# Sums of weight blocks in a feed-forward loop: accumulating DMAs from GpSimd in place of VectorE additions

## The chip, the core and the metric

The kernel runs on one core of one Trainium2 chip. The core has a matrix engine (TensorE, PE), a vector engine (VectorE, DVE), a scalar engine (ScalarE, ACT), GpSimd (POOL), and SyncE (SP), which here only issues DMAs. Each engine takes its own instructions in order; they are tied together by semaphores. The metric is the time of one execution on the device in microseconds, the median of several; lower is better.

## The reference, cut to what matters

A transformer of two layers (`DEPTH = 2`, width 1024) for 512 tokens `x` and 256 context tokens `ctx`. Both layers have an attention, pooling and convolution mixer, and then the feed-forward part on which this case turns. `D_FF` is 2816, that is 22 tiles of 128.

```
def dwconv3(u, w):
    up = jnp.pad(u, ((0, 0), (1, 1), (0, 0)))
    return up[:, :-2] * w[0] + up[:, 1:-1] * w[1] + up[:, 2:] * w[2]

def conv_ffn(h, w_up, w_conv, w_down):
    g, u = jnp.split(h @ w_up, 2, axis=-1)
    return (jax.nn.silu(dwconv3(g, w_conv)) * u) @ w_down
...
    x = x + g2x * conv_ffn(rmsnorm(x, norm2_g[i]) * (1 + sc2x) + sh2x, *ffn_w)
    if i < DEPTH - 1:
        ctx = ctx + g2c * conv_ffn(rmsnorm(ctx, norm2_g[i]) * (1 + sc2c) + sh2c, *ffn_w)
```

The first layer thus works on 768 tokens (512 and 256), the second on 512. Everything is float32.

## The kernel before

**Precision.** The operands of TensorE are of type float32r. To keep the accuracy of float32, each operand x is split in two: ACT copies it to that type (`hi`), DVE subtracts the copy (`lo = x - hi`), and a product is three matmuls (hi hi, hi lo, lo hi). For a block of weights these are `block_hi` (L1503, ACT, counts the semaphore `fw_hi`) and `block_lo` (L2138, DVE, counts `fw_lo`). Both write to a ring of six places of 512 columns, `fw`.

**Units.** The 22 feed-forward tiles go in 11 pairs. The first pair's up projection is done as ordinary products (`up_first`). The other ten pairs are ten units per layer (`Unit(d, i)`, loops over `i` with `d` 0 and 1; the last two units stand outside the loop). On PE a unit is `pair(un, 0)` for the gate weights G, `down` for the down projection of the pair before (weights D), and `pair(un, 1)` for the up weights U (L1163). In the last unit `pair(un, 1)` stands before `down`.

**Block products.** A pair of tiles is computed by a scheme in which the weights are cut in a 2 x 2 arrangement of blocks and seven block products replace eight. The weight matrix of a pair is loaded by SP as two pieces of 512 KB: x = (a11, a12), y = (a22, a21), each block 128 x 512. They lie in `w_raw` (two tiles) or in `fraw_x` and `fraw_y`, in turn. Products 0, 1 and 5 use a11, a22 and a12 as loaded. For the others sums of blocks are needed, and DVE makes them in place (`weight_sum`, L2148), in four steps k = 0 to 3:

a22 += a21, a21 += a11, a11 += a22, a12 += a11.

Step 0 may start when the blocks of a11 and a22 as loaded have been split (`fw_lo` at `op + 1`), step 3 when the block of a12 as loaded has been split (`op + 4`). Each step waits for the one before through `fw_sum`, 80 counts a layer: 20 sets of four. ACT waits for `fw_sum` before it copies block 2 (the third sum) and block 6 (the fourth, L1560, L1588, L1617, L1638).

**Hand-overs around them.** In a PSUM slot two products are added up with a copy taken between them: ACT's `snapshot` (L1546, tiles `gbuf` and `ubuf`), after products 0, 2 and 4, and DVE's `add_part` (L2238). PE waits for the first snapshot before product 2, for the second before product 4, and for `add_part` part 0 (semaphore `c22`) before product 6. DVE's `value` (L2261) forms silu(g) u, ACT's `inner_hi` and DVE's `inner_lo` split it; they are the input of `down`. DVE's `down_part` (L1794) adds the result of `down` to `X`. In the first layer DVE also has `ada_ff` (L1683), products of a vector with columns of a later layer's modulation weights.

**Queues.** The order on each engine is written out by hand in its block of the program. At the end of a unit ACT has: block 6 of U, block 0 of the next G, snapshot, block 1, snapshot, block 2 (waits for the third sum), `inner_hi(1)`, block 3, block 5, `inner_hi(0)`, and, in the next unit, the first snapshot. SP loads the next weights as `fw_lo` reaches the last block of a buffer. POOL has no work in the feed-forward part, except that before it, it sums `hi` and `lo` of the activations (`whole`, L748).

Of the kernel before, what the change touches and what calls it, by code (L numbers as in the profile page):

```python
# [155 lines left out]
def build(nc, dram):  # L156
# [211 lines left out]
    class Unit:  # L368
# [826 lines left out]
    def _(act):  # L1195
# [66 lines left out]
        for L in range(DEPTH):  # L1262
# [293 lines left out]
            def unit(un):  # L1556
# [111 lines left out]
    def _(dve):  # L1668
# [135 lines left out]
        for L in range(DEPTH):  # L1804
# [400 lines left out]
            for t in range(2):  # L2205
# [78 lines left out]
            def unit(un):  # L2284
# [222 lines left out]
```

## Time and profile before

| | |
|---|---|
| time, median of 3 runs | 1591.15 us (1591.05 to 1593.48) |
| the profiled execution's own time | 1591.39 us, span 1589.6 us |
| DVE busy | 1280.8 us (81%) |
| ACT busy | 660.6 us (42%) |
| POOL busy | 110.3 us (7%) |
| mean granted clock of TensorE | 0.96 |
| DMA | 156.69 MB, all issued by SP, 27% of the time of 16 engines |

The first layer's units run from about 400 to 850 us of the span and take some 50 us each; the second layer's run from about 1198 to 1560 us and take some 37 us each. The unit shown for the first layer is that from 553 to 603 us, for the second that from 1275 to 1313 us. In the answers a line such as "start, length, engine, line, operation, out<-in" is one instruction, or several in a row with "x2"; in brackets stands how long the engine was idle before it and what ended that. "SPq" is SP's queue.

### The profile page before, as it was taken

The page shows a single profiled execution, that of the slowest core. Times are in us where ns is not written, and L with a number is a line of the kernel's source. Part 1 is how long each engine was busy: PE and PEld are TensorE (multiplying, and loading weights), DVE is VectorE, ACT ScalarE, POOL GpSimd, SP SyncE. Part 2 cuts the span into 40 slices and gives each one's busy share as a digit, 9 for nine tenths or more (in the row PEclk, how much of TensorE's full clock was granted, in tenths as well). Part 3 has the DMA queues.
Part 4 walks back from the last instruction along what each step waited for, and adds up shares of the span by engine and source line. Part 5 has one row for each costly group of instructions (what it writes and reads, how often), then busy time and mean ns, then how long its engine had stood idle before and what let it go on. Part 6 is the DMA issues. An engine that isn't in the chain of part 4 may idle for free.

```text
span 1589.6 us, 23072 instructions
## 1 busy us (share of the span) xinstructions
PE 1424.9 (90%) x8432; PEld 1279.3 (80%) x8432; DVE 1280.8 (81%) x2039; ACT 660.6 (42%) x1121; POOL 110.3 (7%) x149
## 2 busy tenths in 40 slices
PE   6999899983899999999999889989978888888897
PEld 4788798872888888898889778779967887888786
DVE  5498887789988988888888797787587788777786
ACT  4344764333333333433333244565334444444442
POOL 0025400030000000000000001500020000000000
PEclk9999999996999999999999999999988999999999
DMA  9641012312324232333223322100212222222222
GB/s 388 249 133 54 1 54 102 124 40 93 119 80 146 106 135 85 110 135 116 106 80 146 115 70 93 54 27 27 81 53 79 81 79 79 79 89 95 81 78 80
DMA packets 42420, 156.69 MB, mean 99 GB/s; under 512 B 5104, under 2 KB 6512, under 8 KB 41200
## 3 DMA queue, kind: packets, MB, share of 16 engines
q1 hardware_dynamic: 42352, 155.77, 27.3%
q8 instruction: 44, 0.72, 0.2%
q14 instruction: 24, 0.20, 0.0%
HBM read 153.66 MB, written 2.10 MB: 98 GB/s over the span
## 4 chain that ended last, share of the span: by engine, by line
PE 52%; DVE 26%; issue 10%; ACT 9%; DMA 2%; POOL 1%; DVEq 0%; SPq 0%; ACTq 0%; POOLq 0%
PE ps L829 21%; PE ps L1145 16%; ACT fw_hi L1505 4%; PE ps L767 4%; DVE fw_lo L2142 4%; PE ps L768 3%; PE ps L769 3%; DVE X L1794 2%; DVE ada_out L1683 2%; DVE tmp L1772 2%; DVE tmp L2185 1%; DVE w_raw L2154 1%; DVE H_lo L1781 1%; DMA ada_step<-in_w_step 1%; DVE w_lo L1672 1%
## 5 line engine op out<-in xcount | busy, mean ns | idle before, releaser
L1145 PE MATMUL ps<-H_hi,fw_hi 128*128 128x384 f32 (+1 forms) x640 | 210.0, 328 | 62.1 <-DVE gbuf L2245 36.8
L1794 DVE SCALAR_TENSOR_TENSOR X<-ps,mod,X 128x512 f32<-128x512 f32 (+1 forms) x296 | 179.4, 644 | 50.4 <-PE ps L829 28.6
L1145 PE MATMUL ps<-H_hi,fw_lo 128*128 128x384 f32 (+1 forms) x640 | 206.0, 322 | 0.0
L1145 PE MATMUL ps<-H_lo,fw_hi 128*128 128x384 f32 (+1 forms) x640 | 205.3, 321 | 0.0
L1145 PEld LDWEIGHTS ps<-H_hi,fw_hi 128*128 128x128 f32 x640 | 126.7, 198 | 76.8 <-DVE gbuf L2245 36.7
L1505 ACT ACTIVATE fw_hi<-w_raw 128x512 fp32r<-128x512 f32 (+1 forms) x152 | 109.5, 741 | 183.6 <-PE ps L829 100.0
L829 PE MATMUL ps<-inner_hi,fw_hi 128*128 128x512 f32 x480 | 175.5, 366 | 1.0 <-DVE X L1794 0.8
L829 PE MATMUL ps<-inner_lo,fw_hi 128*128 128x512 f32 x480 | 174.3, 363 | 0.0
L829 PE MATMUL ps<-inner_hi,fw_lo 128*128 128x512 f32 x480 | 172.6, 360 | 0.0
L2142 DVE TENSOR_TENSOR fw_lo<-w_raw,fw_hi 128x512 fp32r<-128x512 f32 (+1 forms) x152 | 125.5, 836 | 45.1 <-ACT fw_hi L1505 43.7
L1145 PE MATMUL ps<-u_hi,fw_hi 128*128 128x384 f32 (+1 forms) x320 | 103.9, 325 | 44.7 <-ACT gbuf L1551 39.5
L1683 DVE SCALAR_TENSOR_TENSOR ada_out<-ada_raw,cb 128x1024 f32<-128x1024 f32 x107 | 130.6, 1220 | 2.9 <-DVE ada_out L1683 0.5
L1145 PEld LDWEIGHTS ps<-H_hi,fw_lo 128*128 128x128 f32 x640 | 128.2, 200 | 0.0
L1145 PEld LDWEIGHTS ps<-H_lo,fw_hi 128*128 128x128 f32 x640 | 127.4, 199 | 0.7
L829 PE MATMUL ps<-H_hi,w_hi 128*128 128x512 f32 (+1 forms) x320 | 112.4, 351 | 12.9 <-DVE H_lo L1781 10.4
L829 PE MATMUL ps<-H_lo,w_hi 128*128 128x512 f32 (+1 forms) x320 | 109.2, 341 | 0.0
L829 PE MATMUL ps<-H_hi,w_lo 128*128 128x512 f32 (+1 forms) x320 | 109.1, 341 | 0.0
L829 PEld LDWEIGHTS ps<-inner_hi,fw_hi 128*128 128x128 f32 x480 | 94.5, 197 | 15.6 <-DVE X L1794 1.9
L829 PEld LDWEIGHTS ps<-inner_hi,fw_lo 128*128 128x128 f32 x480 | 93.0, 194 | 14.1
L829 PEld LDWEIGHTS ps<-inner_lo,fw_hi 128*128 128x128 f32 x480 | 93.7, 195 | 12.4
L1145 PEld LDWEIGHTS ps<-u_hi,fw_hi 128*128 128x128 f32 x320 | 63.1, 197 | 50.2 <-ACT gbuf L1551 38.8
L1505 ACT ACTIVATE fw_hi<-fraw_x 128x512 fp32r<-128x512 f32 (+1 forms) x84 | 57.6, 686 | 108.9 <-PE ps L829 60.3
(265 smaller groups left out, 3552.9 us busy)
## 6 DMA issues: line engine op xcount, KB each, us to landing
ada_raw<-in_w_ada SPq DMA_DIRECT2D x73, 512.0 KB, 3.5
w_raw<-in_w_ff SPq DMA_DIRECT2D x64, 512.0 KB, 4.2
w_raw<-in_w_main SPq DMA_DIRECT2D x54, 512.0 KB, 3.5
fraw_x<-in_w_ff SPq DMA_DIRECT2D x30, 512.0 KB, 3.5
fraw_y<-in_w_ff SPq DMA_DIRECT2D x30, 512.0 KB, 4.4
ada_step<-in_w_step SPq DMA_DIRECT2D x7, 2048.0 KB, 14.7
X<-in_x SPq DMA_DIRECT2D x2, 1024.0 KB, 7.0
cb<-in_cvec SPq DMA_DIRECT2D x2, 1024.0 KB, 7.3
```

Of the source, the lines that this page charges most:

```text
L767: pe.matmul(out, wh[wsl], xh[xsl], start=first, stop=False)
L768: pe.matmul(out, wh[wsl], xl[xsl], start=False, stop=False)
L769: return pe.matmul(out, wl[wsl], xh[xsl], start=False, stop=last)
L829: ins = pe.matmul(job.ps(a, b), ww[:, wsl], xx[:, xk, a:b], start=first and n == 0, stop=last and n == 2)
L1145: ins = pe.matmul(job.ps(o, o + hw), fw[wx][:, w + P * r:w + P * (r + 1)], operand(tx, b, r), start=b in (0, 1, 3, 5) and (r, n) == (0, 0) ...
L1505: act.activation(fw[0][:, 512 * at_block:512 * at_block + n], src, ACT.Copy).then_inc(fw_hi, 1)
L1672: dve.tensor_tensor(w_lo[c % 4][:], w_raw[c % 2][:], w_hi[c % 4][:].bitcast(F32), ALU.subtract).then_inc(chunk_lo, 1)
L1683: dve.scalar_tensor_tensor(ada_out[:], ada_raw[n % 2][:], 1.0, cb[n >= ADA_A2][:, s], ALU.mult, ALU.mult, accum_out=mod[L][:, s, bass.ds(c ...
L1772: dve.scalar_tensor_tensor(tmp[kk % 2][:, a:b], X[:, kk, a:b], amul[:, sg, kk:kk + 1], ss[:, a:b], ALU.mult, ALU.mult).then_inc(t_done[nn], 1)
L1781: dve.scalar_tensor_tensor(H[1][:, kk, a:b], tmp[kk % 2][:, a:b], mod[L][:, sg, m:m + 1], H[0][:, kk, a:b].bitcast(F32), ALU.add, ALU.subt ...
L1794: last = dve.scalar_tensor_tensor(xo, job.ps(a - o, b - o), mod[L][:, s, bass.ds(gate + m, 1)], xo, ALU.mult, ALU.add)
L2142: dve.tensor_tensor(fw[1][:, bs], src, fw[0][:, bs].bitcast(F32), ALU.subtract).then_inc(fw_lo, 1)
```

## The change

1. `weight_sum` is taken out of DVE's program, with its 80 calls a layer. At the end of a unit DVE's block 2 of the next G now stands ahead of `value(un, 1)`, where it stood behind it.
2. POOL gets a part after `whole`: for each set of weights four DMAs that add to their target (`accum_op=ALU.add`). The first adds a21 from the weights in HBM, not from SBUF, to a22; the second adds a11 to a21; both are issued together. The third waits for both, the fourth for the third and for `fw_lo` at `op + 4`.
3. `fw_sum` counts 16 for each DMA, so all waits for it are multiplied by 16.
4. On POOL the units are written out one after the other, without a loop; `self.last` in `Unit` is now true only for the last of them.

```
-            self.d, self.i, self.last = d, i, d == 1 and isinstance(i, int)
+            self.d, self.i, self.last = d, i, d == 1 and isinstance(i, int) and i == (FP - 3) // 2
...
+            def weight_sums(un, what, op, done):
+                x, y = un.raw(what)
+                a11, a12, a22, a21 = x[:, 0:512], x[:, 512:1024], y[:, 0:512], y[:, 512:1024]
+                n = 2 * (LOADS * L + 3 * un.d + un.load_n(what)) + 1 + 12 * un.i
+
+                def add(dst, src):
+                    pool.dma_start(dst, src, accum_op=ALU.add).then_inc(fw_sum, 16)
+                pool.wait_ge(fw_lo, FF_OPS * L + op + 1)
+                add(a22, dram["w_ff"][n][:, 512:1024])
+                add(a21, a11)
+                pool.wait_ge(fw_sum, 16 * (80 * L + done + 2))
+                add(a11, a22)
+                pool.wait_ge(fw_lo, FF_OPS * L + op + 4)
+                pool.wait_ge(fw_sum, 16 * (80 * L + done + 3))
+                add(a12, a11)
+
+            def unit(un):
+                weight_sums(un, "U", un.op(1, 0), un.at(8, 4))
+                if not un.last:
+                    weight_sums(un, "G next", un.at(14, 15), un.at(8, 8))
+            weight_sums(FIRST, "G", FIRST.op(0, 0), 0)
+            for i in range((FP - 1) // 2):
+                for d in range(2):
+                    unit(Unit(d, i))
...
-                act.wait_ge(fw_sum, 80 * L + un.at(8, 11))
+                act.wait_ge(fw_sum, 16 * (80 * L + un.at(8, 11)))
...
-            def weight_sum(x, y, op, done, k):
-                a11, a12, a22, a21 = x[:, 0:512], x[:, 512:1024], y[:, 0:512], y[:, 512:1024]
-                out, b = ((a22, a21), (a21, a11), (a11, a22), (a12, a11))[k]
-                dve.wait_ge(fw_lo, FF_OPS * L + op + (4 if k == 3 else 1))
-                if k:
-                    dve.wait_ge(fw_sum, 80 * L + done + k)
-                dve.tensor_tensor(out, out, b, ALU.add).then_inc(fw_sum, 1)
...
                 block_lo(0, x[:, 0:512], un.at(14, 15))
                 block_lo(1, y[:, 0:512], un.at(14, 16))
-                for g in range(2):
-                    weight_sum(x, y, un.at(14, 15), un.at(8, 8), g)
                 add_part(un, 1, 0)
-                weight_sum(x, y, un.at(14, 15), un.at(8, 8), 2)
+                block_lo(2, x[:, 0:512], un.at(14, 17))
                 value(un, 1)
-                block_lo(2, x[:, 0:512], un.at(14, 17))
                 add_part(un, 1, 1)
                 block_lo(3, y[:], un.at(14, 18))
                 add_part(un, 1, 2)
                 value(un, 0)
                 block_lo(5, x[:, 512:1024], un.at(14, 19))
                 inner_lo(1, un.at(2, 3), inner)
-                weight_sum(x, y, un.at(14, 15), un.at(8, 8), 3)
                 inner_lo(0, un.at(2, 4), inner)
```

DVE before, at the end of a unit of the first layer, from the split of block 1 of the next G (L2142). L2154 is a weight sum, L2244 to L2248 are `add_part`, L2267 is `value`; `tmp_102` is one of two buffers.

```order
L2154 TENSOR_TENSOR fraw_y<-fraw_y 128x512 [waits fw_lo]
L2153 REGISTER_ALU [waits fw_lo]
L2154 TENSOR_TENSOR fraw_y<-fraw_y,fraw_x 128x512 [waits fw_sum]
L2243 REGISTER_ALU
L2244 TENSOR_TENSOR ubuf<-ubuf,ps 128x384 [waits snap]
L2245 TENSOR_TENSOR ubuf<-ubuf,ps 128x384
L2153 REGISTER_ALU [waits fw_lo]
L2154 TENSOR_TENSOR fraw_x<-fraw_x,fraw_y 128x512 [waits fw_sum]
L2266 REGISTER_ALU [waits ff_silu0]
L2267 SCALAR_TENSOR_TENSOR ubuf<-tmp_102,ubuf 128x768 [waits c22]
L2140 REGISTER_ALU
L2142 TENSOR_TENSOR fw_lo<-fraw_x,fw_hi 128x512 [waits fw_hi]
```

DVE after, at the same place. The lines have moved: L2167 is `block_lo`, L2256 to L2260 are `add_part`, L2279 is `value`.

```order
L2167 TENSOR_TENSOR fw_lo<-fraw_y,fw_hi 128x512 [waits fw_hi]
L2255 REGISTER_ALU
L2256 TENSOR_TENSOR ubuf<-ubuf,ps 128x384 [waits snap]
L2257 TENSOR_TENSOR ubuf<-ubuf,ps 128x384
L2165 REGISTER_ALU
L2167 TENSOR_TENSOR fw_lo<-fraw_x,fw_hi 128x512 [waits fw_hi]
L2278 REGISTER_ALU [waits ff_silu0]
L2279 SCALAR_TENSOR_TENSOR ubuf<-tmp_102,ubuf 128x768 [waits c22]
L2260 TENSOR_TENSOR ubuf<-ubuf,ps 128x384 [waits prod]
L2165 REGISTER_ALU
L2167 TENSOR_TENSOR fw_lo<-fraw_y,fw_hi 128x1024 [waits fw_hi]
L2263 TENSOR_TENSOR ubuf<-ubuf,ps 128x384 [waits prod]
```

The three sums are gone, and the `block_lo` that waits for `fw_hi` of block 2 stands between `add_part` and `value`.

POOL after, from the second set of sums of the first layer on; before, POOL had nothing here. `w_raw_69` holds (a22, a21) and `w_raw_68` (a11, a12) of one set, `fraw_y` and `fraw_x` those of another; `in_w_ff` are the weights in HBM.

```order
L767 DMA w_raw_69<-in_w_ff 128x512 [waits fw_lo]
L767 DMA w_raw_69<-w_raw_68 128x512
L767 DMA w_raw_68<-w_raw_69 128x512 [waits fw_sum]
L767 DMA w_raw_68<-w_raw_68 128x512 [waits fw_sum,fw_lo]
L767 DMA fraw_y<-in_w_ff 128x512 [waits fw_lo]
L767 DMA fraw_y<-fraw_x 128x512
L767 DMA fraw_x<-fraw_y 128x512 [waits fw_sum]
L767 DMA fraw_x<-fraw_x 128x512 [waits fw_sum,fw_lo]
```

Each four rows are one set; the third waits for the first two, the fourth for the third and for DVE's blocks.

## Rows read from the trace of the kernel before

**Rows 1.** Page, part 1: busy us (share of span) and instructions.
```profile
PE 1424.9 (90%) x8432; PEld 1279.3 (80%) x8432; DVE 1280.8 (81%) x2039; ACT 660.6 (42%) x1121; POOL 110.3 (7%) x149
```

**Rows 2.** PE in order of time, first layer: start, length, line, operands, [idle before].
```profile
603.08 0.44 PE L1145 MATMUL ps<-u_hi,fw_hi 128*128 128x384 f32 x1 [0.67 <-ACT gbuf L1551]
```

**Rows 3.** PE in order of time, second layer.
```profile
1312.84 0.39 PE L1145 MATMUL ps<-u_hi,fw_hi 128*128 128x256 f32 x1 [1.56 <-ACT gbuf L1551]
```

**Rows 4.** Who waited for the weight sums of L2154: us in all, times.
```profile
  ACT fw_hi L1505: 115.4, 60
```

**Rows 5.** DVE in order of time, first layer, one unit.
```profile
568.85 0.69 DVE L2142 TENSOR_TENSOR fw_lo<-fraw_y,fw_hi 128x512 fp32r<-128x512 f32 x1
...
587.43 0.69 DVE L2142 TENSOR_TENSOR fw_lo<-fraw_x,fw_hi 128x512 fp32r<-128x512 f32 x1
...
591.18 1.50 DVE L2142 TENSOR_TENSOR fw_lo<-w_raw,fw_hi 128x512 fp32r<-128x512 f32 x2
...
595.67 0.69 DVE L2154 TENSOR_TENSOR w_raw<-w_raw,w_raw 128x512 f32<-128x512 f32 x1
596.28 0.95 DVE L2267 SCALAR_TENSOR_TENSOR ubuf<-tmp,ubuf 128x768 f32<-128x768 f32 x1
```

**Rows 6.** ACT in order of time, first layer, the same unit.
```profile
583.23 0.63 ACT L1505 ACTIVATE fw_hi<-fraw_x 128x512 fp32r<-128x512 f32 x1 [8.56 <-PE ps L829]
...
589.90 0.63 ACT L1505 ACTIVATE fw_hi<-fraw_x 128x512 fp32r<-128x512 f32 x1 [4.16 <-DVE fraw_x L2154]
...
596.39 0.64 ACT L1505 ACTIVATE fw_hi<-w_raw 128x512 fp32r<-128x512 f32 x1 [1.69 <-DVE w_raw L2154]
597.26 0.85 ACT L1515 ACTIVATE inner_hi<-ubuf 128x768 fp32r<-128x768 f32 x1 [0.23 <-DVE ubuf L2267]
```

**Rows 7.** ACT in order of time, second layer, one unit.
```profile
1301.87 0.63 ACT L1505 ACTIVATE fw_hi<-w_raw 128x512 fp32r<-128x512 f32 x1 [1.92 <-DVE w_raw L2154]
...
1307.28 0.63 ACT L1505 ACTIVATE fw_hi<-fraw_x 128x512 fp32r<-128x512 f32 x1 [1.60 <-DVE fraw_x L2154]
1307.89 0.63 ACT L1515 ACTIVATE inner_hi<-ubuf 128x512 fp32r<-128x512 f32 x1
...
1313.69 0.63 ACT L1505 ACTIVATE fw_hi<-fraw_x 128x512 fp32r<-128x512 f32 x1 [0.91 <-DVE fraw_x L2154]
```

**Rows 8.** DVE in order of time, second layer, the same unit.
```profile
1299.19 1.83 DVE L2142 TENSOR_TENSOR fw_lo<-w_raw,fw_hi 128x1024 fp32r<-128x1024 f32 x2 [0.26 <-ACT fw_hi L1505]
...
1303.84 0.69 DVE L2142 TENSOR_TENSOR fw_lo<-fraw_y,fw_hi 128x512 fp32r<-128x512 f32 x1
...
1311.77 0.68 DVE L2142 TENSOR_TENSOR fw_lo<-fraw_x,fw_hi 128x512 fp32r<-128x512 f32 x1
```

**Rows 9.** Page, part 6: DMA issues, KB each, median us to landing.
```profile
fraw_x<-in_w_ff SPq DMA_DIRECT2D x30, 512.0 KB, 3.5
fraw_y<-in_w_ff SPq DMA_DIRECT2D x30, 512.0 KB, 4.4
...
out_x<-X SPq DMA_DIRECT2D x8, 256.0 KB, 2.0
```

**Rows 10.** Stretches: busy of five engines, granted clock, DMA share, GB/s.
```profile
593.00:597.00 4.00, 4.00 (x23) 3.74 (x23) 3.36 (x6) 1.42 (x2) 0.00 (x0) 1.00 0.94 342
...
1305.00:1307.00 2.00, 1.78 (x15) 1.58 (x14) 1.97 (x5) 0.60 (x1) 0.00 (x0) 1.00 1.00 387
```

**Rows 11.** DVE, then ACT, in order of time: last unit of second layer.
```profile
1540.95 1.39 DVE L2142 TENSOR_TENSOR fw_lo<-w_raw,fw_hi 128x512 fp32r<-128x512 f32 x2
...
1546.32 0.63 ACT L1505 ACTIVATE fw_hi<-w_raw 128x512 fp32r<-128x512 f32 x1 [2.22 <-DVE w_raw L2154]
```

**Rows 12.** Stretches: length, busy of PE, granted clock, DMA share, GB/s.
```profile
389.00:390.00 1.00, 0.00 (x0) 0.87 0.76 242
...
399.00:400.00 1.00, 0.66 (x2) 0.50 0.82 336
402.00:403.00 1.00, 1.00 (x4) 0.50 0.00 0
```

More of the change, by code:

```diff
@@ L1535, in _ @@
                     freed_by(L, 1).ready(act)
-                    act.wait_ge(fw_sum, 80 * L + 3)
+                    act.wait_ge(fw_sum, 16 * (80 * L + 3))
                     block_hi(2, x[:, 0:512])
@@ L1559, in unit @@
                 snapshot(un, 0, 0)
-                act.wait_ge(fw_sum, 80 * L + un.at(8, 4))
+                act.wait_ge(fw_sum, 16 * (80 * L + un.at(8, 4)))
                 block_hi(un.block(0, 6), x[:, 512:1024])
@@ L1581, in unit @@
                 un.down_job(L, KD - 1).ready(act)
-                act.wait_ge(fw_sum, 80 * L + un.at(8, 7))
+                act.wait_ge(fw_sum, 16 * (80 * L + un.at(8, 7)))
                 block_hi(un.block(1, 2), x[:, 0:512])
@@ L1587, in unit @@
                 snapshot(un, 1, 0)
-                act.wait_ge(fw_sum, 80 * L + un.at(8, 8))
+                act.wait_ge(fw_sum, 16 * (80 * L + un.at(8, 8)))
                 block_hi(un.block(1, 6), x[:, 512:1024])
@@ L1616, in _ @@
             snapshot(un, 0, 0)
-            act.wait_ge(fw_sum, 80 * L + un.at(8, 4))
+            act.wait_ge(fw_sum, 16 * (80 * L + un.at(8, 4)))
             block_hi(un.block(0, 6), x[:, 512:1024])
@@ L1625, in _ @@
             snapshot(un, 0, 2)
-            act.wait_ge(fw_sum, 80 * L + un.at(8, 7))
+            act.wait_ge(fw_sum, 16 * (80 * L + un.at(8, 7)))
             block_hi(un.block(1, 2), x[:, 0:512])
@@ L1637, in _ @@
             snapshot(un, 1, 0)
-            act.wait_ge(fw_sum, 80 * L + un.at(8, 8))
+            act.wait_ge(fw_sum, 16 * (80 * L + un.at(8, 8)))
             block_hi(un.block(1, 6), x[:, 512:1024])
@@ L2212, in _ @@
                     block_lo(1, y[:, 0:512], 2)
-                    weight_sum(x, y, 1, 0, 0)
                 else:
-                    weight_sum(x, y, 1, 0, 2)
                     block_lo(2, x[:, 0:512], 3)
@@ L2222, in _ @@
                 u.last_read(dve.tensor_tensor(ubuf[:, t, 0:w], tmp[t][:, 0:w], u.ps(0, w), ALU.mult))
-                if t == 0:
-                    weight_sum(x, y, 1, 0, 1)
-                else:
+                if t == 1:
                     t_low(H[1][:, 0:4, hw:2 * hw], t3r, H[0][:, 0:4, hw:2 * hw], 5)
@@ L2230, in _ @@
                         inner_lo(tt, tt + 1, inner)
-                    weight_sum(x, y, 1, 0, 3)
             if L == 0:
@@ L2299, in unit @@
                 down_part(un.down_job(L, 0), 0)
-                weight_sum(x, y, un.op(1, 0), un.at(8, 4), 0)
                 gate_taps(un, 0)
-                weight_sum(x, y, un.op(1, 0), un.at(8, 4), 1)
                 for m in range(1, KD):
                     down_part(un.down_job(L, m), m)
-                    if m == 1:
-                        weight_sum(x, y, un.op(1, 0), un.at(8, 4), 2)
                     if m in (1, 3, 5):
@@ L2312, in unit @@
                 ada_ff(un, 4)
-                weight_sum(x, y, un.op(1, 0), un.at(8, 4), 3)
                 block_lo(un.block(1, 6), x[:, 512:1024], un.op(1, 5))
@@ L2344, in _ @@
             block_lo(un.block(1, 1), y[:, 0:512], un.op(1, 1))
-            weight_sum(x, y, un.op(1, 0), un.at(8, 4), 0)
             add_part(un, 0, 0)
-            for g in range(1, 3):
-                weight_sum(x, y, un.op(1, 0), un.at(8, 4), g)
             block_lo(un.block(1, 2), x[:, 0:512], un.op(1, 2))
@@ L2355, in _ @@
             gate_taps(un, 0)
-            weight_sum(x, y, un.op(1, 0), un.at(8, 4), 3)
             block_lo(un.block(1, 6), x[:, 512:1024], un.op(1, 5))
```

## Prediction

> **What bounds the kernel now.** I read the page's busy shares first, then who waited for whom, then the instructions in order of time of one middle unit in each layer. TensorE (PE) is busy 90% of the span [rows 1], and in the feed-forward loops it runs almost without a break, except at a few hand-overs in each unit. One is the hand-over that this change touches: PE stands at the third block product of the next pair until ScalarE (ACT) has taken a copy out of PSUM into `gbuf`. In the first layer that stop is 0.67 us and ends at 603.08 [rows 2]; in the second it is 1.56 us and ends at 1312.84 [rows 3]. So the loops have almost no slack at that place: what makes that copy later stops PE for as long.
>
> What makes the copy late is the weight sums. ACT stood still 115.4 us in all, 60 times, until a sum of VectorE (DVE) was done [rows 4]. The sums are short (0.69 us each) and form a chain. In the first layer's unit the fourth sum of the U weights ends right before ACT's copy of block six at 589.90, which waited 4.16 us for it; the third sum of the next G weights at 595.67, right before ACT's copy at 596.39 [rows 5, 6]. Behind the latter on ACT stands `inner_hi` (597.26), and behind that the copy that frees PE. In the second layer the same two copies are at 1301.87 and 1307.28, after waits of 1.92 and 1.60 us for DVE [rows 7].
>
> **What is removed.** 160 DVE additions (80 a layer) of 0.69 us go, 110 us of DVE's busy time. DVE is not what PE waits for in the down part of a unit, so little of it is worth time. One piece counts: three sums that stood before the first layer's blocks of U at 0.6 us pitch leave, so that the release of the fourth sum, the end of the block at 587.43 + 0.69 = 588.12 [rows 5], comes about 1.4 us sooner, at 586.7 (not the full 1.8, since ACT's copies there began only at 583.23 [rows 6]). In the second layer DVE waits for PE and ACT there, and I count no gain.
>
> **What is added.** 160 DMAs of 256 KB from GpSimd (POOL). Each reads its target as well as its source, and one in four takes its source from HBM, not from SBUF. They come as two together, then one that waits for both, then one that waits for the third and for three more blocks. The trace has no DMA issued by POOL and none that adds. The nearest rows: 256 KB stored takes 2.0 us from issue to landing, 512 KB loaded 3.5 us, and the second of two such loads in a row 4.4 us [rows 9]. An adding DMA of 256 KB moves two reads and a write, as much traffic as a plain one of 512 KB, so I take 3.5 us for a lone one (T), 5.5 us for two together (4.4 plus 1 us for the second issue and for loads beside them) and 3.5 us for the one behind: 9 us for the two rounds (R). Bounds: below 2.0 and 4.6 us (all as quick as the store); above T = 6 and R = 15, if adding or POOL's writing of descriptors costs as much again. In the first layer loads run across the same moment (DMA engines 94% busy from 593 to 597, against 100% for 2 us in the second [rows 10]): T = 4 and R = 10 there.
>
> The Trainium skill ("DMA: Bandwidth & Descriptors", section on the anatomy of a DMA on the GpSimd path) has a fit for such DMAs of about 2.0 us plus the bytes over 436 GB/s, which for 256 KB is 2.6 us, an estimate. No run here shows it yet. By it R would be about 5.8 us, and the total about 1,680, the quick rival below. It speaks of copying alone, and the rows here for loads are not below it; the sum goes by the rows.
>
> **First layer, one unit.** (a) Fourth sum of U: issued at 586.7, landed at 590.7; before, ACT's copy behind it began at 589.90. ACT's copy of block six slips by 0.8 us, and ACT works in order, so what follows slips too. (b) The sums of the next G weights are released by the end of two blocks at 591.18 + 1.50 = 592.68 [rows 5], now 593.5. Two rounds later it is 603.5, where the DVE sum was done at 595.67 + 0.69 = 596.36. (c) The DVE order also changes: the block behind the third sum now stands ahead of `value`. Before, `inner_hi` began 0.87 us after ACT's copy (596.39 to 597.26). Now ACT's copy (0.64), DVE's block (0.69) and `value` (0.95) come one after the other, 2.3 us. `inner_hi` begins at 605.8 in place of 597.26, 8.5 us late, and the way from there to PE's restart stays 5.8 us long. PE has only the blocks it did before to fill that with, so it stops 8.5 us longer. Nine units: 77 us.
>
> **Second layer, one unit.** Release of the fourth sum at 1299.19 + 1.83 = 1301.02 [rows 8], landed 1304.5, where ACT's copy began at 1301.87: 2.7 us. Release of the next set 1303.84 + 0.69 = 1304.53, now 1307.2; plus 9 is 1316.2; plus 2.05 (the same three steps at 512 columns) is 1318.3, in place of 1307.89 [rows 7]: 10.4 us. Nine units: 94 us. After PE's restart the fourth sum of G is also a DMA; ACT's copy behind it began at 1313.69 [rows 7], and would begin 3.5 us after the block that releases it, 1311.77 + 0.68 + 3.5 = 1315.95 [rows 8], 2.3 us late, of which about 1.2 is slack until PE's fifth block: 1.1 us, times nine, 10 us. In the first layer PE's blocks are half as long again and hide it.
>
> **Ends.** In the last unit the sums of U are released at 1540.95 + 1.39 = 1542.34 and ACT took the third at 1546.32 [rows 11]; with 9 us it is 1551.3, 5 us late, once a layer: 10 us. The second layer's first set has the same shape and costs some 4 us more. The U sums of ordinary units cost nothing: released at 568.85 + 0.69 = 569.54, needed at 583.23 [rows 6], 13.7 us for two rounds of 10. If R passed 13.7 this cover would be gone, and every us over it would cost a us. In the second layer the down part is two thirds as long, so the cover is about 10 us.
>
> **Clock.** In a long stop of PE before the loop the granted clock fell to 0.50, that is from 2.4 to 1.2 GHz (0.87 from 389 to 390, with PE idle), and was still 0.50 from 402 to 403, after PE had started again in the stretch from 399 to 400 [rows 12]. The new stops are 9 to 12 us. A few blocks at half speed cost at most some 2 us a unit, but part lies under waits for ACT. I take 1 us, times 18: 18 us (bounds 0 and 36).
>
> **Sum.** 77 + 94 + 10 + 14 + 18 = 213 us on the profiled execution's 1,591.39 us (span 1,589.6), which stands at the median of 1,591.15: 1,804 us. The same steps at the lower bound: 2.3 us a unit in the first layer and 4.5 in the second, 61 us, 1,652. At the upper: 15.5 and 22.5, and 4 to 5 us for the U sums that are no longer covered in the second layer, about 385 us, 1,980.
>
> **Rivals.** Quick DMAs (0.17): the added traffic costs next to nothing, a DMA takes 2.0 to 2.6 us, R is 4.6 to 5.8. For it: the 256 KB row; against it: the second read, and the loads alongside. 1,652 to 1,680.
> Slow DMAs (0.20): adding runs at half the rate or POOL needs microseconds to issue each. T = 5 to 6, R = 13 to 15. For it: nothing in the trace bounds it. Against it: the DMA engines stand idle between loads. 1,910 to 1,980.
> Faster (0.03): the sums land before ACT needs them, and DVE's relief is what counts. That decides only if two rounds take under 596.39 - 592.68 - 1.4 = 2.3 us in the first layer and about half that in the second, that is 1.2 us a DMA, under every row of [rows 9]. Its price is the 1.4 us that DVE is ahead in nine units: some 10 us less, 1,581.
> No change (0.02): DVE was only a stage of the wait, and PE's own products hide the rest. The stops of [rows 2, 3] speak against it.
> My forecast, T and R as above, has 0.58.
>
> **Numbers.** The time is that of the forecast, 1,804. The range takes in the upper part of the quick case and the lower part of the slow one: 1,665 to 1,950, which leaves out about half of the one and a third of the other, 0.15 in all. What a measurement of this kernel can tell from no change is about 0.2%, 3 us. Slower has 0.58 + 0.17 + 0.20 = 0.95, the same 0.02, faster 0.03.
>
> **What would show it.** PE's stop before the third block of each pair grows from about 1 us to about 9 and 12, ended by the `gbuf` copy; ahead of it ACT's copy of `w_raw` or `fraw_x` waits for a DMA for the third sum. DVE's busy time falls by 110 us. The landing times of POOL's DMAs give T and R directly. The prediction is wrong if POOL's DMAs land in less than 2 us, if DVE's stops and not ACT's hold PE, or if the granted clock falls through whole units, so that each block and not only the stop is longer.

## The result, and the profile after

The changed kernel takes 1847.55 us (median of 4 runs, 1846.15 to 1849.42), the kernel before, run beside it, 1592.32 us (4 runs). The ratio is 1.160, 95% interval [1.158, 1.162]: 16% slower. The forecast was 1,804 us, range 1,665 to 1,950; the mechanism was as forecast and the size a sixth too small (213 us forecast, 258 us between the two profiled spans).

The page of the changed kernel, parts 1, 3 and 4. It answers to [rows 1]: PE is busy 79% of the span in place of 90%, though its busy us grew by 32; DVE lost 97 us (110 were forecast: 160 additions at 0.69 us each; they overlapped their neighbours and took 0.61 us of DVE's time each). POOL's queue q0, which the kernel before did not use, holds 160 DMAs with 144 packets each (23040 / 160), and 20% of the chain that ended last is DMA.

```profile
PE 1457.2 (79%) x8432; PEld 1313.3 (71%) x8432; DVE 1183.6 (64%) x1879; ACT 659.4 (36%) x1121; POOL 249.9 (14%) x309
...
q0 software_dynamic: 23040, 41.95, 12.9%
...
PE 38%; DVE 22%; DMA 20%; issue 10%; ACT 8%; POOL 1%; DVEq 0%; SPq 0%; ACTq 0%
```

Part 5 of the same page: busy us and mean ns, then idle time ahead and what ended it.

```profile
L1170 PE MATMUL ps<-u_hi,fw_hi 128*128 128x384 f32 (+1 forms) x320 | 123.9, 387 | 241.4 <-ACT gbuf L1576 218.5
...
L1530 ACT ACTIVATE fw_hi<-w_raw 128x512 fp32r<-128x512 f32 (+1 forms) x152 | 109.3, 741 | 307.5 <-DMA w_raw<-w_raw 216.8
```

PE stood still 218.5 us for ACT's copy into `gbuf` (the stop of [rows 2, 3], 39.5 us in all before), and ACT 216.8 us for POOL's DMAs into `w_raw`, where it had waited for DVE [rows 4].

Part 6: KB each, then median us from issue to landing, to be held against [rows 9].

```profile
w_raw<-w_raw POOLq DMA_DIRECT2D x66, 256.0 KB, 3.2
...
w_raw<-in_w_ff POOLq DMA_DIRECT2D x22, 256.0 KB, 4.5
...
fraw_y<-fraw_x POOLq DMA_DIRECT2D x18, 256.0 KB, 5.7
```

A DMA that runs alone lands in 3.2 us (forecast for T: 3.5). The first two of a set, issued together, take 4.5 and 5.7 us in the median; these two figures mix sets with loads beside them and sets without, which the experiments take apart.

Now one unit of the first layer in order of time (start, length, engine, line, operands, idle before). It is the unit of [rows 5, 6], 40.02 us later.

```profile
626.01 0.69 DVE L2167 TENSOR_TENSOR fw_lo<-fraw_x,fw_hi 128x512 fp32r<-128x512 f32 x1
...
627.00 0.86 POOL L767 DMA_DIRECT2D fraw_x<-fraw_x  x1 [10.58 <-DVE fw_lo L2167]
...
630.25 0.64 ACT L1530 ACTIVATE fw_hi<-fraw_x 128x512 fp32r<-128x512 f32 x1 [4.49 <-DMA fraw_x<-fraw_x]
...
631.53 1.50 DVE L2167 TENSOR_TENSOR fw_lo<-w_raw,fw_hi 128x512 fp32r<-128x512 f32 x2
...
631.78 0.33 SPq L508 DMA_DIRECT2D fraw_x<-in_w_ff  x1
...
632.31 0.33 SPq L508 DMA_DIRECT2D fraw_y<-in_w_ff  x1
...
632.90 0.33 SPq L504 DMA_DIRECT2D ada_raw<-in_w_ada  x1
...
633.32 0.87 POOL L767 DMA_DIRECT2D w_raw<-in_w_ff  x1 [5.46 <-DVE fw_lo L2167]
...
633.86 1.22 POOL L767 DMA_DIRECT2D w_raw<-w_raw  x1
...
641.93 0.86 POOL L767 DMA_DIRECT2D w_raw<-w_raw  x1 [6.85 <-DMA w_raw<-w_raw]
...
645.17 0.63 ACT L1530 ACTIVATE fw_hi<-w_raw 128x512 fp32r<-128x512 f32 x1 [10.13 <-DMA w_raw<-w_raw]
...
646.44 0.95 DVE L2279 SCALAR_TENSOR_TENSOR ubuf<-tmp,ubuf 128x768 f32<-128x768 f32 x1
...
647.43 0.84 ACT L1540 ACTIVATE inner_hi<-ubuf 128x768 fp32r<-128x768 f32 x1 [1.63 <-DVE ubuf L2279]
...
652.72 0.47 ACT L1576 ACTIVATE gbuf<-ps 128x384 f32<-128x384 f32 x1
...
653.24 0.69 PE L1170 MATMUL ps<-u_hi,fw_hi 128*128 128x384 f32 x1 [10.49 <-ACT gbuf L1576]
```

Read it as a chain. The end of DVE's block (633.03) releases POOL at 633.32. The third DMA can start only when both of the first pair have landed: 8.6 us from first issue to third issue. ACT's copy follows 3.24 us later, at 645.17. So two rounds took 645.17 - 633.03 = 12.1 us. Then come DVE's block and `value`, 2.26 us to `inner_hi`, and PE starts again after a stop of 10.49 us. SP's loads go out 0.4 to 1.5 us ahead of POOL's pair: two ring loads (631.78, 632.31) and a load of modulation weights (632.90), 512 KB each. The matmuls right after the stop come every 0.32 us, those from 658.13 on every 0.17 us.

One unit of the second layer, the same chain. It starts with the two loads beside the pair; there are no modulation weights in this layer:

```profile
1457.79 0.86 SPq L508 DMA_DIRECT2D w_raw<-in_w_ff  x2
...
1458.23 0.69 DVE L2167 TENSOR_TENSOR fw_lo<-fraw_y,fw_hi 128x512 fp32r<-128x512 f32 x1
...
1459.22 0.87 POOL L767 DMA_DIRECT2D fraw_y<-in_w_ff  x1 [5.35 <-DVE fw_lo L2167]
...
1466.11 0.86 POOL L767 DMA_DIRECT2D fraw_x<-fraw_y  x1 [5.13 <-DMA fraw_y<-fraw_x]
...
1469.35 0.63 ACT L1530 ACTIVATE fw_hi<-fraw_x 128x512 fp32r<-128x512 f32 x1 [9.28 <-DMA fraw_x<-fraw_y]
...
1476.29 0.58 PE L1170 MATMUL ps<-u_hi,fw_hi 128*128 128x256 f32 x1 [10.80 <-ACT gbuf L1576]
...
1504.33 0.86 POOL L767 DMA_DIRECT2D fraw_x<-fraw_x  x1 [7.10 <-DVE fw_lo L2167]
...
1507.59 0.63 ACT L1530 ACTIVATE fw_hi<-fraw_x 128x512 fp32r<-128x512 f32 x1 [4.62 <-DMA fraw_x<-fraw_x]
...
1509.06 0.39 PE L1170 MATMUL ps<-H_hi,fw_hi 128*128 128x256 f32 x1 [2.84 <-ACT ubuf L1576]
```

Two rounds: 1469.35 - 1458.92 = 10.4 us, with 6.9 in the first. The last three rows show a second stop that the prediction did not name: the fourth sum of U holds ACT's copy of block six, behind which stands the copy of PSUM into `ubuf`, and PE waits 2.84 us for that. The stretches around these stops (length, busy of PE, PEld, DVE, ACT, POOL, granted clock, DMA share, GB/s):

```profile
653.00:656.00 3.00, 2.76 (x9) 2.76 (x10) 1.27 (x2) 0.19 (x1) 0.69 (x1) 0.50 0.48 87
...
658.00:662.00 4.00, 4.00 (x25) 4.00 (x24) 2.95 (x5) 0.95 (x2) 0.00 (x0) 1.00 0.19 50
...
1472.00:1480.00 8.00, 3.71 (x17) 3.71 (x18) 4.05 (x6) 2.88 (x6) 0.86 (x1) 0.50 0.18 33
```

After both stops PE starts at 0.50 of its clock (1.2 in place of 2.4 GHz); in the first layer's unit it is at 1.00 in the stretch from 658 on.

### The profile page after: what moved, and what is told of

It reads as the page before. It is cut to its first block, busy times and chain, and to the rows that moved or that the text cites. A ratio compares the mean times of both kernels' runs of the same rounds, so it can differ in the third digit from the quotient of the medians.

```text
span 1847.6 us, 23012 instructions
## 1 busy us (share of the span) xinstructions
PE 1457.2 (79%) x8432; PEld 1313.3 (71%) x8432; DVE 1183.6 (64%) x1879; ACT 659.4 (36%) x1121; POOL 249.9 (14%) x309
## 3 DMA queue, kind: packets, MB, share of 16 engines
q0 software_dynamic: 23040, 41.95, 12.9%
## 4 chain that ended last, share of the span: by engine, by line
PE 38%; DVE 22%; DMA 20%; issue 10%; ACT 8%; POOL 1%; DVEq 0%; SPq 0%; ACTq 0%
PE ps L854 15%; PE ps L1170 9%; DMA w_raw<-w_raw 9%; ACT fw_hi L1530 4%; DVE fw_lo L2167 4%; DMA fraw_y<-fraw_x 4%; PE ps L792 3%; PE ps L794 3%; PE ps L793 3%; DVE X L1819 2%; DMA fraw_x<-fraw_y 2%; DVE tmp L2202 2%; DMA fraw_x<-fraw_x 2%; DVE ada_out L1708 2%; DVE tmp L1797 1%
## 5 line engine op out<-in xcount | busy, mean ns | idle before, releaser
L1170 PE MATMUL ps<-u_hi,fw_hi 128*128 128x384 f32 (+1 forms) x320 | 123.9, 387 | 241.4 <-ACT gbuf L1576 218.5
L2167 DVE TENSOR_TENSOR fw_lo<-w_raw,fw_hi 128x512 fp32r<-128x512 f32 (+1 forms) x152 | 125.6, 836 | 216.1 <-ACT fw_hi L1530 215.5
L1170 PEld LDWEIGHTS ps<-u_hi,fw_hi 128*128 128x128 f32 x320 | 79.5, 248 | 247.9 <-ACT gbuf L1576 180.4
L1530 ACT ACTIVATE fw_hi<-w_raw 128x512 fp32r<-128x512 f32 (+1 forms) x152 | 109.3, 741 | 307.5 <-DMA w_raw<-w_raw 216.8
L2167 DVE TENSOR_TENSOR fw_lo<-fraw_x,fw_hi 128x512 fp32r<-128x512 f32 (+1 forms) x84 | 64.2, 764 | 157.5 <-ACT fw_hi L1530 157.5
L1170 PE MATMUL ps<-u_lo,fw_hi 128*128 128x384 f32 (+1 forms) x320 | 119.4, 373 | 0.0
L1170 PE MATMUL ps<-u_hi,fw_lo 128*128 128x384 f32 (+1 forms) x320 | 118.0, 369 | 0.0
```

What stands on the lines that cost most here:

```text
L1170: ins = pe.matmul(job.ps(o, o + hw), fw[wx][:, w + P * r:w + P * (r + 1)], operand(tx, b, r), start=b in (0, 1, 3, 5) and (r, n) == (0, 0) ...
L1530: act.activation(fw[0][:, 512 * at_block:512 * at_block + n], src, ACT.Copy).then_inc(fw_hi, 1)
L2167: dve.tensor_tensor(fw[1][:, bs], src, fw[0][:, bs].bitcast(F32), ALU.subtract).then_inc(fw_lo, 1)
```

## The experiments

The table has the mean period of the nine ordinary units of each layer (from the start of a unit's first `gbuf` copy to that of the next), the interval between the layers (from the last such copy of the first layer's units to the first of the second's, with the last unit and the mixer in it), and the end (from the last unit's copy to the end of the span). It is worked out from the starts of the 60 `gbuf` copies in each trace; the time is the median of the runs (for e7_plain of a single one).

| kernel | time us | layer 1 unit | layer 2 unit | between | end |
|---|---|---|---|---|---|
| before | 1592.3 | 51.2 | 37.9 | 338.4 | 51.2 |
| after | 1847.6 | 63.0 | 51.7 | 353.0 | 62.1 |
| e1_u_only | 1604.4 | 50.7 | 37.9 | 348.5 | 58.5 |
| e2_g_only | 1772.3 | 60.8 | 46.8 | 344.5 | 55.4 |
| e3_fourth | 1644.6 | 53.3 | 41.0 | 338.6 | 56.5 |
| e4_u_pool_alu | 1593.8 | 51.4 | 37.6 | 340.1 | 52.7 |
| e5_order | 1819.7 | 61.1 | 50.1 | 354.2 | 62.3 |
| e6_late_load | 1811.3 | 59.5 | 50.3 | 354.4 | 62.4 |
| e7_plain | 1770.9 | 58.8 | 48.3 | 348.0 | 58.0 |
| e8_u_nine | 1587.9 | 50.7 | 37.7 | 339.5 | 51.2 |
| e9_order_late | 1779.1 | 58.1 | 48.9 | 353.9 | 61.2 |

So of the 258 us of the changed kernel, 107 stand in the first layer's nine units, 124 in the second's, 14.6 between, 10.9 at the end and 1.4 ahead of the first unit.

**e1 to e3: which sums cost.** Each leaves part of the sums to DVE, in the order of the kernel before, and gives the others to POOL's DMAs. "U" are the sums of a unit's U weights, "Gn" those of the next pair's G, "first" the very first set. The code is cut to the one line in which the three differ.

```
 # which sums (0 to 3 of a set) are POOL's DMAs; the rest are DVE's additions
 # (in the changed kernel all of them are; the DMAs' sums get a semaphore of their own here)
+POOL_SUMS = {"first": [],           "U": [0, 1, 2],    "Gn": []}           # e1
+POOL_SUMS = {"first": [0, 1, 2],    "U": [],           "Gn": [0, 1, 2]}    # e2
+POOL_SUMS = {"first": [3],          "U": [3],          "Gn": [3]}          # e3
```

> Only the first three sums of each U set are GpSimd DMAs (30 of 80 sums a layer, 60 in all); the fourth sum and all G sums stay VectorE additions in their old places. Theory (a sum costs what its two rounds exceed the cover of the down part, 13.7 us in the first layer and about 10 in the second, against 8.6 to 9.3 us measured for U sets in the changed kernel): these cost nothing, 1580 to 1595 us, at best some 10 us faster since VectorE is 1.4 us ahead in the first layer. Rival (the traffic or GpSimd's issues slow the kernel wherever they stand): 60 of 160 DMAs, so about 3/8 of the loss of 255 us, 1690.

Measured: 1604.44 us, ratio 1.0075 [1.0056, 1.0095]. A miss by 9 us, and the table shows where: no ordinary unit is longer, but the interval with the first layer's last unit is (+10.2) and so is the end (+7.3). In the last unit of the second layer of e1_u_only POOL, then ACT:

```profile
1549.19 0.87 POOL L789 DMA_DIRECT2D w_raw<-in_w_ff  x1 [21.45 <-DVE fw_lo L2195]
...
1556.22 0.86 POOL L789 DMA_DIRECT2D w_raw<-w_raw  x1 [5.28 <-DMA w_raw<-w_raw]
```

```profile
1559.44 0.63 ACT L1558 ACTIVATE fw_hi<-w_raw 128x512 fp32r<-128x512 f32 x1 [8.80 <-DMA w_raw<-w_raw]
```

ACT waits 8.80 us for the set, where it waited 2.22 in [rows 11]. No down part stands between release and need there.

> Only the first three sums of each G set are DMAs; the order on VectorE is the old one (value before the split of block 2). Theory: this is where nearly all of the loss stands. First layer release plus R of 12.1 us plus 0.87 us gives an inner_hi 8.4 us late, plus 2 us at the lower clock; second layer with R of 10.2 us 7.6 us late plus 1: together about 175 us and 4 for the second layer's first set, 1770 us (1750 to 1790). Rival (loss shared by number of DMAs): 1680 to 1690.

Measured: 1772.34 us, ratio 1.1131 [1.111, 1.1152], as expected. With 60 of the 160 DMAs it has 181 of the 255 us.

> Only the fourth sum of each set is a DMA, all other sums are VectorE's. Theory: with 3.5 us from release to landing, ScalarE's copy of block 6 of U slips by 1.7 us in the first layer, of which about 1.1 reaches TensorE's restart, and 2.7 us plus 1.1 us for the G set in the second layer: 9 x 1.1 + 9 x 3.8 = 44 us, 1635 us (1620 to 1650). Rival (fourth sums are hidden, since TensorE has four blocks queued): under 1600.

Measured: 1644.63 us, ratio 1.0334 [1.0312, 1.0356], within the range, 10 us above its middle. A unit grows by 2.2 us in the first layer and 3.2 in the second. ACT's copy of block six is 1.5 us later there in the mean of the first layer's units (1.7 expected) and 2.7 in the second's (2.7 expected). So the slip came out as expected, but what it costs PE did not: in the first layer all of it and more reached the unit's length (1.1 us expected), in the second less than expected (3.2 of 3.8), and 5.3 us at the end were not in the sum. That the total fits within 10 us is in part luck.

The three add up to 12.9 + 180.8 + 53.1 = 247 us. They have the order on DVE of the kernel before, so this is to be held against the changed kernel in that order, e5_order below, which is 227 us slower than the kernel before, and not against the changed kernel's 255 us. Taken apart, the three parts cost 20 us more than together: some of their waits cover each other.

**e4: the same sums added by POOL itself.** U's sums 0 to 2, no DMA, each waiting for the one before; the first takes a21 from SBUF. All else is on DVE in the order of the kernel before. The edit at its core:

```
-pool.dma_start(dst, src, accum_op=ALU.add).then_inc(fw_sum, 16)
+pool.tensor_tensor(dst, dst, src, ALU.add).then_inc(fw_sum, 16)
```

> As in the first run the three first sums of each U set leave VectorE, but GpSimd adds them itself (three additions one behind the other) in place of DMAs. GpSimd's additions of 128 x 1536 took 3.4 to 3.7 us, so about 1.2 us each here, 4 us in all, under the cover. Theory (U sums are covered, VectorE's relief is worth up to 1.4 us in nine units): 1578 to 1592. Rival (GpSimd and VectorE hinder each other on SBUF operands): 1592 to 1610.

Measured: 1593.76 us, ratio 1.0007 [0.9997, 1.0018]: no change, just above the range expected and inside that of the rival. POOL, then DVE, in order of time in one of its sets:

```profile
571.45 1.29 POOL L769 TENSOR_TENSOR fraw_y<-fraw_y 128x512 f32<-128x512 f32 x1 [47.40 <-DVE fw_lo L2177]
...
572.89 1.28 POOL L769 TENSOR_TENSOR fraw_y<-fraw_y,fraw_x 128x512 f32<-128x512 f32 x1
...
574.31 1.55 POOL L769 TENSOR_TENSOR fraw_x<-fraw_x,fraw_y 128x512 f32<-128x512 f32 x1
```

```profile
572.88 4.69 DVE L2222 SCALAR_TENSOR_TENSOR tmp<-gbuf,vec,tmp 128x511 f32<-128x511 f32 x4
```

The same four operations of DVE (`gate_taps`) in the kernel before:

```profile
571.11 2.68 DVE L2185 SCALAR_TENSOR_TENSOR tmp<-gbuf,vec,tmp 128x511 f32<-128x511 f32 x4
```

Three sums take 4.4 us, less than the first round alone of the DMA form, and they are nearly covered in the last units too (340.1 and 52.7 against 348.5 and 58.5 in e1_u_only). But the rival's mechanism is there too. Where POOL's additions run beside them, DVE's `gate_taps` take 4.69 us in place of 2.68; over the units' loops those at 128x511 that meet an addition of POOL take 1.44 us in the mean (0.74 to 1.86), those that meet none 0.75. So DVE's busy time falls by 8 us (1280.8 to 1272.5), where e8_u_nine below, which takes six sums fewer off it, has 31 us less: what DVE was spared, it lost again. Its products into `X`, which read PSUM, did not get longer (0.61 us in the first layer in both).

**e5: the order on DVE.** The changed kernel with `value` ahead of the block behind the third sum, as in the kernel before.

```
-block_lo(2, x[:, 0:512], un.at(14, 17))
 value(un, 1)
+block_lo(2, x[:, 0:512], un.at(14, 17))
```

> The changed kernel with one edit undone: VectorE's value(un, 1) stands again ahead of the split of block 2 of the next G. Theory (the split waits for the third sum, value does not; three steps of 2.3 us become 0.87): 1.4 us a unit, 18 units, 25 us faster than the changed kernel, 1822 us (1815 to 1830). Rival (order is no matter, ScalarE is the chain): 1845 to 1850.

Measured: 1819.65 us against 1593.03, ratio 1.1418 [1.1399, 1.1437], 28 us under the changed kernel. ACT in order of time in the unit of the long listing:

```profile
639.90 0.63 ACT L1530 ACTIVATE fw_hi<-w_raw 128x512 fp32r<-128x512 f32 x1 [10.02 <-DMA w_raw<-w_raw]
640.44 0.83 ACT L1540 ACTIVATE inner_hi<-ubuf 128x768 fp32r<-128x768 f32 x1
```

`inner_hi` begins 0.54 us after the copy, not 2.26: with the sums late, `value` had long been done. So 1.7 us of each ordinary unit were no cost of the DMAs but of where DVE's block now stands. This confirms step (c).

**e6: SP's loads out of the way.** The changed kernel with SP's third ring load of a unit held until the next G set's third sum has landed. SP works in order, so in the first layer the load of modulation weights behind it is held too.

```
 sp.wait_ge(fw_lo, FF_OPS * L + un.op(1, 5))
+sp.wait_ge(fw_sum, 16 * (80 * L + un.at(8, 11)))
 load_ff(L, 3 * un.d + 4, un.i)
 load_ada_ff(un, 4)
```

> The changed kernel, with SyncE's load of the next unit's D weights held until the third sum of the next G set has landed. Theory (the first round takes 8.6 us in the first layer and 6.8 in the second, against 5.1 for the U sets, because it runs beside 1 to 1.5 MB of loads): the first round falls to about 5.1 us everywhere, R to 8.4, 3.5 and 1.7 us a unit less, 47 us in all, 1800 us (1790 to 1812). Rival (the G rounds are long of themselves, or the held load is late for ScalarE's copies of D): no gain, 1840 or more.

Measured: 1811.28 us, ratio 1.1372 [1.1353, 1.1391], 36 us under the changed kernel. POOL, ACT and SP's queue in order of time in the unit of the long listing:

```profile
622.41 0.87 POOL L768 DMA_DIRECT2D w_raw<-in_w_ff  x1 [5.47 <-DVE fw_lo L2168]
...
628.01 0.86 POOL L768 DMA_DIRECT2D w_raw<-w_raw  x1 [3.84 <-DMA w_raw<-w_raw]
...
631.25 0.63 ACT L1531 ACTIVATE fw_hi<-w_raw 128x512 fp32r<-128x512 f32 x1 [7.10 <-DMA w_raw<-w_raw]
```

The first round takes 5.6 us where it took 8.6, and the second is 3.24 us as before. Over all sets of the next G in the changed kernel the first round took 8.2 to 9.8 us in the first layer's units (mean 9.0) and 6.4 to 8.8 in the second's (mean 7.2); in e6_late_load it was 5.6 to 6.0 with one exception of 7.7. The U sets of the ordinary units, which have no load beside them, had 5.5 to 5.9 in the changed kernel too (once 6.9). What makes the first round long is therefore the overlap with the 512 KB loads, not POOL: 3.4 us more in the mean of the first layer, where three loads of 512 KB go out ahead of the pair in each unit, and 1.6 us in the second, where there are two. In the last unit of each layer the U set has loads beside it as well, and its first round took 8.7 and 6.7 us.

**e7: what adding costs.** The changed kernel with plain copies; nothing is added.

```
-pool.dma_start(dst, src, accum_op=ALU.add).then_inc(fw_sum, 16)
+pool.dma_start(dst, src).then_inc(fw_sum, 16)
```

> The changed kernel with its 68-odd DMAs on the weight sums as plain copies, without the addition: the block sums are then overwritten by their source, so the output isn't the reference's. Everything else, the queue, the waits, the bytes written and the order, stays. Theory 'the addition has a price': one of these DMAs lands in 3.2 us in the changed kernel (median from issue to landing); with one read in place of two I put it at about 2.7 us. Each ordinary unit has two of them in a row on its path, so it would be about 1 us shorter, and the whole 20 units take 1825 (1810 to 1835). By the fit of the Trainium skill's page DMA: Bandwidth & Descriptors the same DMA would take 2.6 us. Rival 'what costs is the trip, not the addition': landing stays at 3.2 us and the time at 1845 to 1850.

Measured: 1770.89 us in one run, 77 us under the changed kernel: the theory's sign was right and its size, 22 us, less than a third. (The edit turns all 160 DMAs into copies, not "68-odd".) The page of e7_plain, parts 3 and 6:

```profile
q0 software_dynamic: 12800, 41.95, 6.3%
...
w_raw<-w_raw POOLq DMA_DIRECT2D x66, 256.0 KB, 2.3
```

POOL in order of time, the same set as above:

```profile
618.25 0.54 POOL L767 DMA_DIRECT2D w_raw<-in_w_ff  x1 [4.81 <-DVE fw_lo L2167]
618.78 0.54 POOL L767 DMA_DIRECT2D w_raw<-w_raw  x1
625.19 0.54 POOL L767 DMA_DIRECT2D w_raw<-w_raw  x1 [5.88 <-DMA w_raw<-w_raw]
```

A plain DMA has 80 packets where the adding one has 144, POOL spends 0.54 us on each where it spent 0.86 and 1.22, and one lands in 2.3 us where it took 3.2. I had expected 1 us a unit (two DMAs, half a us each). Three rounds are in line on a unit's path, not two, each 0.9 us or more shorter; the pair's first round shrinks most (6.9 against 8.6 us here), and two rounds fall from 12.1 to 9.5 us. In the mean of the first layer's units the two rounds give 3.2 us and the fourth sum of U 1.0 us, which is nearly all of the 4.3 us that a unit lost. So of the changed kernel's 258 us some 78 (the two spans) are the price of adding in the DMA rather than copying. The packets show where it goes: an adding DMA is 128 packets of 2 KB (and 16 of 4 bytes), a copying one 64 of 4 KB (and 16), and a data packet of either kind takes about as long (0.18 and 0.17 us in the mean). Per DMA that is 1.49 us against 0.70 us of the 16 engines' time (12.9% of 1847.6 us and 6.3% of 1769.1 us, over 160). How much of it is the second read and how much the greater number of packets, these runs do not separate.

The Trainium skill ("DMA: Bandwidth & Descriptors", the anatomy of a DMA on the GpSimd path) has a fit by which such a DMA would take 2.6 us, an estimate. The traces show 2.3 us for the copy and 3.2 us for the adding one: the estimate is a little high for the copy and too low for the adding one, and the measurement decides.

**e8: only the sums that are covered.** e1_u_only with the last unit's U sums back on DVE.

```
-POOL_SUMS = {"first": [], "U": [0, 1, 2], "Gn": []}
+POOL_SUMS = {"first": [], "U": [0, 1, 2], "U last": [], "Gn": []}
```

> U's sums 0 to 2 by DMA in nine units of each layer, the last unit's and all other sums on VectorE. Theory 'U's DMA sums are covered wherever a down part runs beside them, and in the last unit there is none': the two last intervals, which grew by 10.1 and 7.3 us with U's sums by DMA everywhere, go back to those of before, and the ordinary units stay at 50.9 and 37.7 us: 1590 (1586 to 1593), at most 5 us under the kernel before. Rival 'those sums cost at the end of a layer for another reason, such as the mixer weights' loads or GpSimd's own queue': 1597 to 1604.

Measured: 1587.89 us against 1592.33, ratio 0.9973 [0.9962, 0.9983]: 0.27% faster than the kernel before, the only version here that beats it. The interval between is 339.5 us (348.5 in e1_u_only, 338.4 before) and the end 51.2. ACT in the last unit of e8_u_nine:

```profile
1541.24 0.63 ACT L1560 ACTIVATE fw_hi<-w_raw 128x512 fp32r<-128x512 f32 x1 [2.22 <-DVE w_raw L2211]
```

The wait is the 2.22 us of [rows 11] to the hundredth. With it the miss of e1_u_only is explained. Where the 4 us of gain come from I only read from the table (0.5 us a unit in the first layer, 0.2 in the second). In the first layer e4_u_pool_alu, which relieves DVE of the same sums, has 51.4 us and not 50.7; the longer `gate_taps` shown there can account for it, since here they are as short as before (mean 661 ns, 898 in e4_u_pool_alu); that the one follows from the other is argued, not shown. Which wait of PE the relief shortens was not followed.

**e9: e5 and e6 together.**

> Both edits at once: the value step ahead of block_lo(2), and SP's ring load held until the third sum of the next gate set has landed. Apart they took 28 and 36 us off the changed kernel. Theory 'they shorten two different steps of one chain (VectorE's 1.4 us ahead of nothing that is needed, and the DMAs' first round beside the loads)': they add up, 1783 (1775 to 1795). Rival 'both give back the same wait': 1805 to 1815, that of the better one alone.

Measured: 1779.07 us, ratio 1.1163 [1.1146, 1.118], 68 us under the changed kernel; 28 and 36 give 64. The two are separate steps of one chain. Even with both, and at the same first round of 5.6 us, the kernel is 187 us slower than before: that is what is left of the DMAs' latency, with the half clock behind it (in the first layer PE still stops 5.8 us in the mean for `gbuf`, where it was 0.7).

## Why the prediction was right, and 44 us low

The chain of one unit, cut at four instructions of ACT: its copy of block two of U, that of block six of U, that of block two of the next G (the third sum), and the first `gbuf` copy, which frees PE. Each row of the table is the stretch between two of them, in us longer than in the kernel before; measured is the mean of nine units, worked out from the starts of these copies in the two traces:

| step | layer 1 forecast | measured | layer 2 forecast | measured |
|---|---|---|---|---|
| (a) fourth sum of U | 0.8 | 0.9 | 2.7 | 2.7 |
| two rounds of the next G | 6.3 | 8.7 | 6.3 | 8.1 |
| (c) block and `value`, to the `gbuf` copy | 1.4 | 1.4 | 1.4 | 1.4 |
| from there to the next U: clock, fourth sum of G | 1.0 | 0.9 | 2.1 | 1.6 |
| unit | 9.5 | 11.9 | 12.5 | 13.8 |

- **The stop.** PE's stop before the third block was to grow from about 1 us to about 9 and 12, ended by `gbuf`. In the mean it is 11.0 and 10.4 us (0.7 and 1.6 before). The place and what ends it are right. The forecast put the whole loss of the second layer's unit into this one stop; in fact 2.8 us of it stand in PE's wait for `ubuf` (2.87 us a unit, 0.12 before), where the fourth sum of U hits PE directly. The sum holds all the same, since the slip was in the chain.
- **T, the lone DMA.** 3.5 us; measured 3.2 us from POOL's issue, and 0.3 us from the release to the issue (626.70 to 627.00), together 3.5. Right; the 4 us taken for the first layer were half a us too much. The reason given for it, that an adding DMA of 256 KB has the traffic of a plain one of 512 KB, does not add up: two reads and a write of 256 KB are 768 KB, a read and a write of 512 KB are 1024.
- **R, two rounds.** This is the term that was mis-sized, in its first half. 10 us was taken for the first layer and 9 for the second; the units shown have 12.1 and 10.4, and the means are 2.4 and 1.8 us over the forecast. The first round was put at 5.5 us, 4.4 by the row for loads and 1 for the second issue and the loads beside it, and at half a us more in the first layer. e6_late_load shows that 5.5 was right for an undisturbed pair (5.6) and that the loads add 3 us in the first layer's unit shown (3.4 in the mean) and 1.3 in the second's (1.6). [rows 10] had the DMA engines at 94 and 100% at just this moment; I read them as a small surcharge. Cost: (2.4 + 1.8) x 9 = 38 us.
- **Steps (a) and (c).** The release comes 1.44 us sooner in the unit shown (626.70 against 588.12 + 40.02), forecast 1.4. ACT's copy of block six slips by only 0.33 us there (630.25 against 589.90 + 40.02), but by 0.3 to 1.3 in the nine units and 0.9 in the mean. `inner_hi` comes 2.26 us after the copy, forecast 2.3, and e5_order undoes it. Right.
- **U sets of ordinary units.** Forecast to cost nothing; e1_u_only: 50.7 and 37.9 us, nothing. Right, in both layers.
- **Ends.** 14 us forecast, 26.9 measured (14.6 + 10.9 and 1.4 at the start). I had 5 us for each last unit at R = 9. e1_u_only gives 10.2 and 7.3 us for the U sets alone; the first round of the set shown took 7.0 us there, not 5.5, with two ring loads issued 1.2 to 1.6 us ahead of it. Cost: 13 us.
- **Clock.** 18 us forecast with bounds 0 and 36. This was not low. In the unit shown 14 matmuls at 0.32 us in place of 0.174 are 2.0 us, but the kernel before has stretches at 0.50 too, 2.6 and 3.7 us a unit in the mean of the two layers (11.9 and 15.6 us after), and these are no longer where they were. Net, PE's busy time grew by 1.05 us a unit in the first layer and 2.07 in the second, 28 of the 32.3 us of the page; of the second, at most 1.6 us show in the chain (last row but one of the table, with the fourth sum of G in it). A kernel that keeps PE busy through the stop was not tried.
- **The shortfall.** R 38 us and ends 13 us, less about 5 us that clock and fourth sums of G were put too high, give the 45 us between 213 and 258.
- **The rivals.** The quick case (2.0 to 2.6 us a DMA) falls with 3.2 us; it would have been near if the DMAs only copied, and even e7_plain, at 2.3 us, takes 1771 and not 1,680, since loads and the second issue stretch the pair. The slow case's T of 5 to 6 us falls too, though its R of 13 is nearly reached beside the loads (9.0 + 3.5 in the first layer's mean). Faster and no change fall with 255 us. The forecast for e1_u_only, made after the result, failed where the prediction's own "Ends" were: 10 us there had been written and not carried over.

Two stretches of the kernel before in which PE was busy throughout and the granted clock was at its lower level (length, busy of PE, PEld, DVE, ACT, POOL, granted clock, DMA share, GB/s):

```profile
615.00:618.00 3.00, 3.00 (x10) 2.71 (x9) 2.78 (x5) 1.24 (x2) 0.00 (x0) 0.50 0.00 0
1284.00:1287.00 3.00, 3.00 (x13) 2.71 (x12) 2.58 (x5) 1.25 (x3) 0.00 (x0) 0.51 0.82 321
```

## What to carry to other kernels

Price a chain of dependent DMAs by rounds, and each round by what else is on the DMA engines at that moment: a pair of 256 KB that takes 5.6 us alone took 8.6 beside three loads of 512 KB and 6.9 beside two. Such a DMA is worth its place only where release and need are further apart than the whole chain; look for the one iteration without that cover, mostly the last. And where a change moves an instruction between a wait and what the bottleneck needs, put the needed one first: here that alone was 28 us. Moving short additions to another engine is not free either: POOL's own additions, which cost no round, made DVE's neighbours in time longer (e4_u_pool_alu).

## What the runs showed of the hardware

- An adding DMA of 256 KB issued by POOL: 3.2 us to landing, 144 packets, 1.49 us of the 16 engines' time; a copying one: 2.3 us, 80 packets, 0.70 us (after, e7_plain).
- A dependent pair of adding DMAs has its first round in 5.6 us with no load beside it, 8.2 to 9.8 us with three loads of 512 KB and 6.4 to 8.8 us with two (e6_late_load, after).
- DVE's `gate_taps` at 128x511, whose operands lie in SBUF, take 0.75 us alone and 1.44 us in the mean where an addition of POOL with SBUF operands overlaps them (e4_u_pool_alu).
- POOL is busy 0.86 us for issuing an adding DMA and 1.22 us for the second of a pair, 0.54 us for a copying one, and starts 0.3 us after the DVE instruction that releases it.
- PE's granted clock falls inside a stop, ahead of PE's restart. In the stop of 12.71 us that ends at 1529.53 (second layer) it is 0.95 over the 4 us from 1518, 0.50 from 1522 to 1533 with the restart in it, and 0.63 from 1533 to 1536. It also fell in the kernel before after a stop of only 2 us: PE started again at 613.63 after 1.95 us, the clock was 1.00 from 614 to 615 and 0.50 from 615 to 618, with PE busy throughout (the first of the two rows above). The rows of the changed kernel:

```profile
1518.00:1522.00 4.00, 0.00 (x0) 0.00 (x0) 0.00 (x0) 0.00 (x0) 0.86 (x1) 0.95 0.49 90
1522.00:1533.00 11.00, 3.48 (x16) 3.48 (x17) 5.68 (x9) 3.95 (x7) 0.86 (x1) 0.50 0.14 24
1533.00:1536.00 3.00, 3.00 (x19) 3.00 (x19) 1.92 (x2) 1.53 (x3) 0.00 (x0) 0.63 0.19 30
```
